# Filler products on TensorE between and inside the stages of a two-block transformer kernel

**Profile.** The page is one execution under the profiler, slowest core; times in us unless marked ns, Lnnn a source line. Parts: engine busy times, 40 slices in busy tenths (PEclk is TensorE's granted clock), DMA queues, the critical chain, the costliest instruction groups (busy, mean ns, idle before and its releaser), DMA issues. The chain is left out here.

```text
span 2719.2 us, 44617 instructions
## 1 busy us (share of the span) xinstructions
PE 2555.8 (94%) x19016; PEld 2049.0 (75%) x19016; DVE 1500.9 (55%) x2210; ACT 949.7 (35%) x1423; POOL 286.8 (11%) x232
## 2 busy tenths in 40 slices
PE   8999999999999999999879897999989998999898
PEld 7888766678887666788658785788878766788786
DVE  3374388633753886446456565745555595445522
ACT  4223225532232255443444243433321323433321
POOL 0000030110000301100432220100004001000011
PEclk9999999999999999999989998999999998999999
DMA  4232223123222231132100002332334211222231
GB/s 139 96 98 96 95 94 136 63 71 101 93 94 102 94 136 63 66 101 94 70 6 4 3 4 94 136 106 93 120 128 186 70 57 62 91 95 93 93 113 51
DMA packets 56394, 238.20 MB, mean 88 GB/s; under 512 B 6592, under 2 KB 7360, under 8 KB 47616
## 3 DMA queue, kind: packets, MB, share of 16 engines
q1 hardware_dynamic: 56192, 235.30, 24.8%
HBM read 231.08 MB, written 4.19 MB: 87 GB/s over the span
## 5 line engine op out<-in xcount | busy, mean ns | idle before, releaser
L348 PE MATMUL banks<-b_h,pin_pair 128*128 128x512 f32 x2304 | 528.4, 390 | 0.0
L348 PEld LDWEIGHTS banks<-b_h,pin_pair 128*128 128x128 f32 x2304 | 431.1, 188 | 89.0
L348 PE MATMUL banks<-ffh,ff_pair 128*128 128x512 f32 x2016 | 457.3, 389 | 0.0
L348 PEld LDWEIGHTS banks<-ffh,ff_pair 128*128 128x128 f32 x2016 | 378.3, 188 | 78.7 <-DVE ff_pair L334 0.2
L348 PE MATMUL banks<-b_h,pab_pair 128*128 128x512 f32 x792 | 182.3, 392 | 2.3 <-DVE pab_pair L334 2.3
L348 PEld LDWEIGHTS banks<-b_h,pab_pair 128*128 128x128 f32 x792 | 149.6, 189 | 33.8 <-DVE pab_pair L334 2.7
L2870 DVE TENSOR_TENSOR ff<-ff_c,ff 128x512 fp32r<-128x512 f32 x44 | 30.4, 692 | 204.8 <-ACT ff L2858 203.5
L334 DVE TENSOR_TENSOR pin_pair<-pin_raw,pin_pair 128x1024 fp32r<-128x1024 f32 x50 | 61.3, 1226 | 135.1 <-ACT pin_pair L327 135.1
L334 DVE TENSOR_TENSOR pin_pair<-first,pin_pair 128x1024 fp32r<-128x1024 f32 x50 | 61.3, 1226 | 127.0 <-ACT pin_pair L327 127.0
L327 ACT ACTIVATE ff_pair<-ff_raw 128x1024 fp32r<-128x1024 f32 x58 | 61.4, 1059 | 182.2 <-PE banks L348 182.2
L1242 DVE SCALAR_TENSOR_TENSOR x<-banks,modf,x 128x512 f32<-128x512 f32 x32 | 24.0, 749 | 171.2 <-PE banks L366 171.2
(11 more groups left out here) (540 smaller groups left out, 4553.5 us busy)
## 6 DMA issues: line engine op xcount, KB each, us to landing
ff_raw<-in_ffn_up SPq DMA_DIRECT2D x58, 512.0 KB, 3.6
pin_raw<-in_w_in SPq DMA_DIRECT2D x50, 512.0 KB, 3.5
first<-in_w_in SPq DMA_DIRECT2D x48, 512.0 KB, 3.5
dn_raw<-in_ffn_down SPq DMA_DIRECT2D x16, 1408.0 KB, 6.6
dil_ada_ring<-in_ada_w SPq DMA_DIRECT2D x20, 1024.0 KB, 7.0
first<-in_ffn_up SPq DMA_DIRECT2D x30, 512.0 KB, 3.6
mla_ada_ring<-in_ada_w SPq DMA_DIRECT2D x12, 1024.0 KB, 9.7
pab_raw<-in_ab_in SPq DMA_DIRECT2D x23, 512.0 KB, 3.4
```

Source lines behind the costliest of these rows:

```text
L348: mm = nc.tensor.matmul(bank, w(a, k), x(b, k), start=k == 0 and i == 0, stop=k == kt - 1 and i == 2)
```

**Starting point.**

| what | value |
|---|---|
| time, median of 3 runs | 2731.67 us (2726.71 to 2733.73) |
| span of the profiled execution, its own time | 2719.2 us |
| PE busy | 2555.8 us (94%), 19016 instructions |
| PE weight loads | 2049.0 us (75%) |
| DVE busy | 1500.9 us (55%) |
| ACT busy | 949.7 us (35%) |
| POOL busy | 286.8 us (11%) |
| mean granted TensorE clock | 0.970 |

**Reference program.**

```python
def first_block(x, ...):
    for layer in range(2):
        h = rms_norm(x, norm_g[layer])
        p = h @ w_in[layer]
        c_q, c_kv, k_r, gate_a, dil_qkv, gate_b = jnp.split(p, split_points, axis=-1)
        a = mla_attention(c_q, c_kv, k_r, ...) * jax.nn.silu(gate_a)
        b = dilated_attention(dil_qkv, cos_d, sin_d) * jax.nn.silu(gate_b)
        x = x + jnp.concatenate([a, b], axis=-1) @ w_out[layer]
    return rms_norm(x, final_g)

# second block, by layer:
#   y = modulated norm(x);  layer 0: HGRN2 | RWKV7,  layer 1: Fourier | conformer convolution
#   x = x + gate * (concat(parts) @ w_out)
#   x = x + gate * conv_ffn(modulated norm(x))
def _conv_ffn(h, w_up, conv_w, conv_b, w_down):
    u, v = jnp.split(h @ w_up, 2, axis=-1)
    u = _dwconv(u, conv_w, conv_b)
    return (jax.nn.silu(u) * v) @ w_down

# HGRN2, chunk by chunk, for both directions
def step(state, xs):
    q_n, k_n, v_n, dec_n = xs
    o_n = jnp.einsum('bchd,bhdv->bchv', q_n, state)
    return state * dec_n[..., None] + jnp.einsum('bchd,bchv->bhdv', k_n, v_n), o_n

# RWKV7, token by token, for both directions
def step(state, inp):
    r_t, w_t, k_t, v_t, a_t, b_t = inp
    sa = jnp.einsum('bhvk,bhk->bhv', state, a_t)
    state = (state * w_t[:, :, None, :] + sa[..., None] * b_t[:, :, None, :]
             + v_t[..., None] * k_t[:, :, None, :])
    return state, jnp.einsum('bhvk,bhk->bhv', state, r_t)
```

**Modification.**

`spare_products` is new: matmuls of operands that are in SBUF at that point, into a bank that is free. More `idle_products` and some `spare_products` stand at stage ends and heads, behind the first input tile of a normed projection, and at three places of the HGRN and RWKV stages. At the end of the RWKV finish and of the feed-forward up stage PE also waits for semaphores ahead of them. No instruction that computes the result is changed.

```diff
--- before.py
+++ after.py
@@ -243,6 +243,13 @@
         nc.tensor.matmul(m.ps[:, bank, 0:P], m.ident[:], m.ident[:], start=True, stop=True)
 
 
+def spare_products(nc, out, w, x, count):
+
+
+    for n in range(count):
+        nc.tensor.matmul(out, w(n), x(n), start=True, stop=True)
+
+
 class NormedHalves:
 
 
@@ -300,6 +307,8 @@
                                                stop=k == KD - 1 and i == 2)
                 if k == KD - 1:
                     mm.then_inc(made, 1)
+            if k == 0:
+                idle_products(self.nc, self.m, 6, 8)
 
 
 def rope_pieces(nc, dve, chain, x, tmp, cos, sin, swap):
@@ -970,6 +979,7 @@
                                             start=k == 0 and (a, b) == (0, 0),
                                             stop=k == nq - 1 and (a, b) == (1, 0), skip_group_check=True)
 
+                idle_products(nc, m, 6, 10)
                 pe.wait_ge(high, 1)
                 pe.wait_ge(lifted, 1)
                 for a, b in ((0, 0), (0, 1), (1, 0)):
@@ -1189,7 +1199,11 @@
                     return parts[:, b, k]
 
                 if whole:
-                    idle_products(nc, m, 5, 6)
+                    idle_products(nc, m, 5, 12)
+                else:
+                    wide = P if mods is not None else 3 * P
+                    spare_products(nc, m.ps[:, 5, 0:wide], lambda n: src[:, 0, n, 0:P],
+                                   lambda n: src[:, 0, n, 0:wide], 12)
                 for t in range(KD):
                     if t >= 4:
                         pe.wait_ge(added, t - 3)
@@ -1201,6 +1215,7 @@
                             if t == (2 * q + 1) // per + 2:
                                 ada.sum(pe, q)
                 sums.sum(pe)
+                idle_products(nc, m, 5, 10)
 
             @block.gpsimd
             def _(pool):
@@ -1983,6 +1998,8 @@
                         p = slice(CH * (n % 4), CH * (n % 4) + CH)
                         nc.tensor.matmul(bank(s)[p, u * CH:u * CH + CH], ke[:, r, n * CH:n * CH + CH],
                                          qd[:, r, u * CH:u * CH + CH], start=False, stop=False, skip_group_check=True)
+                    if s == 0:
+                        idle_products(nc, m, 3, 50)
                     pe.wait_ge(levelled, 6 * s + 6)
                     for t in range(TT):
                         x = t * P + 2 * CH * (1 - d)
@@ -2057,8 +2074,10 @@
                     if s in (5, 7):
                         totals((s - 5) // 2)
                 totals(2)
+                idle_products(nc, m, 3, 12)
                 values(sets - 1)
                 totals(3)
+                idle_products(nc, m, 3, 20)
 
 
 LEVELS = 6
@@ -2422,6 +2441,8 @@
                     for i in range(PAIRS):
                         nc.tensor.matmul(m.ps[:, 4 + i], g2[:, i * P:i * P + P], rr[:, 14], start=True, stop=True)\
                             .then_inc(gated, 1)
+                if d == 0:
+                    idle_products(nc, m, 2, 40)
                 for i in range(PAIRS):
                     turn(i)
                     if d == 0 and i == 0:
@@ -2451,6 +2472,7 @@
                 if d == 1:
                     dots((2, 3))
                 maps(PAIRS - 1)
+                idle_products(nc, m, 4, 12)
 
             @block.scalar
             def _(act):
@@ -2653,6 +2675,7 @@
                                                   stop=s == RN - 1, skip_group_check=True)
                         if s == RN - 1:
                             mm.then_inc(read, 1)
+                idle_products(nc, m, 3, 8)
 
             @block.vector
             def _(dve):
@@ -2700,6 +2723,8 @@
                         variance(i - 2)
                 variance(2)
                 variance(3)
+                pe.wait_ge(logged, 1)
+                idle_products(nc, m, 4, 44)
 
             @block.scalar
             def _(act):
@@ -2823,7 +2848,7 @@
                     def _(pe):
                         idle_products(nc, m, 6, 3)
                         norm.spread.stretch(pe)
-                        idle_products(nc, m, 6, 12)
+                        idle_products(nc, m, 6, 24)
                         norm.first_products(pe, (m.ps[:, 0], m.ps[:, 1]), pair, split, made)
                         for t in range(2, 2 * FF_TILES):
                             pe.wait_ge(split, t + 1)
@@ -2831,6 +2856,16 @@
                                 pe.wait_ge((copied, joined)[t % 2], t // 2 - 3)
                             products(nc, m.ps[:, t % 8], lambda a, k: pair[:, t % 3, a, k],
                                      lambda b, k: h[:, b, k], KD).then_inc(made, 1)
+                        pe.wait_ge(copied, FF_TILES - 3)
+                        if l == 0:
+                            spare_products(nc, m.ps[:, 4, 0:256], lambda n: pair[:, 0, n % 2, n % KD],
+                                           lambda n: h[:, 0, n % KD, 0:256], 22)
+                        else:
+                            pe.wait_ge(joined, FF_TILES - 3)
+                            for n in range(11):
+                                for e in range(2):
+                                    nc.tensor.matmul(m.ps[:, 4 + e, 0:256], pair[halves(e), 0, 0, n % KD],
+                                                     h[halves(e), 0, n % KD, 0:256], start=True, stop=True)
 
                     @block.scalar
                     def _(act):
@@ -3030,6 +3065,7 @@
                     mm = nc.tensor.matmul(m.ps[:, 2, i * P:i * P + P], spread[:, i], m.ident[:], start=i == 0,
                                           stop=i == TT - 1, skip_group_check=True)
                 mm.then_inc(stretched, 1)
+                idle_products(nc, m, 3, 24)
 
             @block.scalar
             def _(act):
```

**Outcome.** The kernel now needs 1.5% more time.

The changed kernel takes 2770.17 us (median of 4 runs, 2769.05 to 2780.74) against 2732.7 us for the kernel before in the same comparison. The ratio is 1.0149, with a 95% interval of 1.0126 to 1.0172: the change makes the kernel slower by about 1.5%, some 37 to 41 us.

The account below looks back on a forecast made before the run. The prediction took the kernel as PE-bound (94% of the span) except at joints and recurrence heads. Gains of 27 us less 10 us of filler overrun gave net 17 us: 2731.7 - 17 = 2714.7, so 2714 us, range 2699 to 2729 us.

Parts of the forecast that it names:

- 27 us back: At stage joints and recurrence heads: the gross gain claimed from holding the clock up, about 2 us a joint, 27 us.
- 10 of it in the RWKV part: RWKV units, states and finish, with small matmuls in chains: a gain of 10 us from the clock staying up.
- The head of the first down projection: One of the two down projections, which together were to give back 5 us as the clock stays up.
- the step that the clock falls a few microseconds after PE has run dry: At stage joints and recurrence heads: the clock falls to 0.50 after PE runs dry and stays there into real work.
- A dozen stage ends and heads by 0.3 us each: At a dozen stage ends and heads: fillers outlast their gap by 0.3 us each, part of the 10 us cost.
- the size of a filler: All fillers: one product leaves two records of about 0.11 us at full clock, so takes about 0.21 us.
- The heads of the normed projections: Heads of three norm-and-project stages: a gain of 6 us from the clock staying up.
- The attention heads: Two attention heads: a gain of 4 us from the clock staying up.
- The 50 fillers of the HGRN part: HGRN part: 50 fillers take 11 us where PE was idle about 7 us, so some 4 us late.
- The 44 in the RWKV finish: RWKV finish: 44 fillers overrun their gap by 1 to 2 us.
- The other side: Clock still drops at barriers, fillers run at half speed (0.36 us each) and delay real products: 2745 us; slower had chance 0.08.

Follow-up runs that it names:

- run 37: Not a run label: in the kernel before, the RWKV scores had run 37 matmuls in 2 us at clock 0.50.

**Why the prediction was wrong.**

**The main cause.** The prediction was 2714 us, 17 us less than before; the kernel takes 2770.17 us, 37.5 us more. The loss is the fillers' own time, where it stands in front of a barrier or of products that are ready. Five groups of fillers were put into the kernel before, two by themselves and three together. Ten fillers behind the token sums (matmuls of one column that sum the squares of each token) at the end of each output and down projection cost 14.6 us (2735.5 against 2720.89 us); eight behind the first input tile of each normed projection cost 12.1 us (2732.97 us); ten at the head of low-rank attention, 50 in the first HGRN set and 12 ahead of the last HGRN values cost 10.5 us together (2728.7 against 2718.18 us). That is 37.2 us, against 37.5 us for the whole change. The changed kernel without these five groups is still at +5.4 us (2723.62 us), so the parts add up to a little more than the whole: 42.6 us against 37.5 us by the medians and 41 us by the ratio.

**The gain came in one part of the launch only.** The prediction expected 27 us back from real work that ran at half clock behind idle stretches, 10 of it in the RWKV part and 17 at the heads of attention, projections and feed-forward. In the HGRN and RWKV parts the mechanism held: the mean granted clock there rose from 0.92 to 0.98, and scores that had run 37 matmuls in 2 us at 0.50 ran 66 in 2 us at 1.00. Ahead of them it went from 0.98 to 0.97, behind them from 0.97 to 0.98. Over the launch it rose from 0.970 to 0.974 in the traces (0.977 to 0.980 in the changed kernel's other three executions). The head of the first down projection was meant to give 2.5 us and still had 0.51 in its first 7 us; the second went from 0.56 to 0.76.

What failed at these heads is the step that the clock falls a few microseconds after PE has run dry, so that fillers in the gap would hold it. At the head of attention in the kernel before, PE ended a train of one-column sums at 408.62 us, and the clock was at 0.50 from 409 us on (the third number from the end of each window):

```profile
407.00:409.00 2.00, 1.62 (x15) 1.53 (x14) 1.93 (x4) 0.00 (x0) 0.00 (x0) 1.00 0.00 0
409.00:411.00 2.00, 0.11 (x1) 0.12 (x1) 1.03 (x4) 0.84 (x1) 0.00 (x0) 0.50 0.00 0
```

In the changed kernel the fillers in that gap ran at 0.50 from the first one on, and so did the ten behind the token sums of the first block's output projection. How much of the 27 us was gained gross was not measured. The busy times give an estimate: PE's busy time less that of all fillers was 2514.8 us before and 2492.6 us in the kernel without the five groups, 22 us less. But it was 2505.3 us in a kernel with eight fillers a head and the clock at 0.970 as before, so up to 9 of the 22 us are scatter of this sum, and the gain was some 13 to 22 us.

**"A dozen stage ends and heads by 0.3 us each" was the term that failed most.** Behind the token sums, all that a stage still has to do is one small ACT instruction and one DVE instruction, over at 575.09 us where PE's ten fillers end at 579.04 us (first block, first layer). There is no gap there to fill, only a barrier, and a barrier waits for PE as for the others: DVE's idle time grew from 4.30 to 8.29 us. The idle time that the profile shows at that place comes behind the barrier, where the fillers ahead of it can't reach. And the size of a filler was taken at full clock (0.21 us a product), while the ten took 4.61 us, 0.46 us each, at 0.50. With these fillers as the only change, the six groups of ten cost 2.4 us each, eight times the term. (The terms against the change, 4, 1 to 2 and 12 times 0.3 us, make about 9 us and not 10; that changes nothing.)

**The heads of the normed projections were booked as a gain of 6 us, and the eight fillers there cost 12.1 us.** The prediction does not say on which side of the gap these fillers stand. In the first block's second layer PE's gap of 1.36 us is ahead of the products of the second weight tile, since it waits for that tile's lower half from DVE. The fillers come behind those products, and the products of the second input tile could have followed at once. The same eight fillers placed ahead of that wait took 2718.19 us, 2.7 us less than before (ratio 0.9988, 0.9978 to 0.9997). So not the number of fillers was the cost, but their place.

**The attention heads were booked as a gain of 4 us.** The gap there is 2.27 us, the ten fillers took 4.61 us at half clock, and the query products came behind them.

**The 50 fillers of the HGRN part were priced right.** About 11 us of fillers against 7 us of idle time, "some 4 us late", was forecast; they took 11.43 us against 7.63 us. The 44 in the RWKV finish, forecast to overrun by 1 to 2 us, took 10.09 us, and the next stage's products started 13.8 us behind the last of this one's instead of 12.5 us (kernel without the five groups against the kernel before). The 12 ahead of the last values were not looked at one by one, and there the trace of before shows no gap: +2.84 us.

**The other side had the right mechanism and too low a chance.** The prediction named it: the clock still drops at barriers, the fillers run at half speed, and real products wait. It gave slower 0.08 and 2745 us, with 0.36 us a filler; that is the mean over both levels, and at 0.50 a filler took 0.46 us. The cost at the stage ends was visible ahead in the trace of the kernel before: PE's last sums end at 561.58 us and the stage's last DVE instruction at 562.09 us, so 0.5 us of slack, where ten fillers take 2.1 us even at 0.21 us each.

**The rival.** That the loss came from the clock or from DVE and POOL meeting, and not from the fillers' time, is ruled out as the main cause by the groups put in alone: it had under 5 us for each of the first two, and 14.6 and 12.1 us were measured. The clock does enter the price: the same ten fillers take twice as long at 0.50. Which fillers among the rest cost the last 5.4 us was not tried; the trace points to the 24 ahead of the conformer's output projection, 7.53 us in a gap of 4.46 us, with its products 4 us later. The 40 ahead of the first RWKV unit (9.09 us in a gap of 5.34 us) put its first products some 3.7 us late, and at full clock these made up all but about 1 us of it.

**What to carry to other kernels.**

A filler is sure to cost nothing only if the next thing on its engine's queue waits at least as long as all the fillers take (here 1.95 us of fillers in gaps of about 1.4 us were still free): find the wait in the timeline, put the fillers directly ahead of that wait instruction, and count them by their time at half clock, because that is the clock at which they will often run. Never put them ahead of a barrier on the word of an idle stretch that lies behind it, and let them end at the instruction that ends the other engines' work, not at the one that ends PE's. A gap behind a train of one-column matmuls may already lie at half clock when it opens, so read the clock of the window at its start before booking a gain. Price each group by itself in the kernel before; here three such kernels gave 14.6 + 12.1 + 10.5 us and so found nearly all of the loss.

**What the runs showed of the hardware.**

The clock does not only fall while PE is idle. These windows of the changed kernel lie at the end of the first block's output projection:

```profile
571.00:573.00 2.00, 2.00 (x20) 2.00 (x19) 0.25 (x1) 1.70 (x3) 0.00 (x0) 1.00 0.00 0
573.00:575.00 2.00, 2.00 (x11) 2.00 (x12) 0.09 (x1) 1.30 (x3) 0.00 (x0) 0.56 0.00 0
```

PE is busy in all of both, with the token sums, matmuls of one column, up to 574.43 us, and the clock falls in the second. It stayed at 0.50 through the ten fillers behind them (4.61 us), so fillers do not restore it at once. The Trainium skill, in "TensorE: Matmul & The Clock Gate", section "Part 1: The HAM clock gate", says that the array has two clock levels and that activity releases the lower one; the traces agree, with 0.50 and 1.00 in the windows that lie within one level, and records of the same 128x128 filler of 0.23 us (4.61 us for 20) and 0.114 us (11.43 us for 100).

Most of POOL's additions in the dilated attention take 2.35 us. The first of each layer took 8.48 to 8.90 us in all eight traces. In the profiled execution of the changed kernel, and in no other trace, the fourth did too: 8.94 us, where it took 2.49 us in the kernel before. These are timeline lines of the kernel after and then of the kernel before:

```profile
376.37 8.94 POOL L668 TENSOR_TENSOR dil_both<-dil_pt 128x1024 f32<-128x1024 f32 x1 [4.91 <-ACT dil_pt L853]
...
377.48 5.62 DVE L550 SCALAR_TENSOR_TENSOR dil_ada_acc<-dil_ada_ring,sc,dil_ada_acc 128x256 f32<-128x256 f32 x14
385.36 1.89 PE L770 MATMUL banks<-dil_both,ones 128*64 128x128 f32 x16 [2.91 <-POOL dil_both L668]
```

```profile
347.08 8.54 POOL L659 TENSOR_TENSOR dil_both<-dil_pt 128x1024 f32<-128x1024 f32 x1 [31.47 <-ACT dil_pt L844]
...
350.95 2.46 DVE L541 SCALAR_TENSOR_TENSOR dil_ada_acc<-dil_ada_ring,sc,dil_ada_acc 128x256 f32<-128x256 f32 x6
...
369.13 5.34 DVE L541 SCALAR_TENSOR_TENSOR dil_ada_acc<-dil_ada_ring,sc,dil_ada_acc 128x256 f32<-128x256 f32 x8
371.70 2.49 POOL L659 TENSOR_TENSOR dil_both<-dil_pt 128x1024 f32<-128x1024 f32 x1 [4.91 <-ACT dil_pt L844]
```

The two long additions ended 2.21 us behind the end of DVE's train (385.31 and 383.10 us after, 355.62 and 353.41 us before), so POOL stood until the train was through and then took about its usual time. At 371.70 us in the kernel before it was DVE that stood while POOL worked: its 8 instructions from 369.13 us took 5.34 us, and 8 of the same kind from 374.92 us took 3.24 us. All 14 of these additions together took 63.4 us in the profiled execution of the changed kernel, 49.2 us before and 48.7 to 49.1 us in all six experiments. The Trainium skill, in "SBUF — State Buffer", section "SBUF: two separate sides", says that DVE (in an instruction with two SBUF inputs, for one) and POOL share a port pair which the one that starts first holds for its whole instruction. The trace agrees, with the addition that the loser lost to a whole train and not to one instruction. The fourth addition made PE wait 2.91 us in the first layer and 2.92 us in the second, and the products behind each wait ran partly at half clock (0.66 and 0.67 over 5 us). In the first layer the scores ahead of the wait came 4.7 us later than in the kernel before, those behind it 9.3 us later: about 4.6 us a layer, 9 us in all. That execution exceeds its three fellows by 10 to 12 us; those have no trace, so the link is likely and not shown.
